# A two-part transformer stack on one core: loops written out, and the dense work around the delta rule's pair products cut into quarters and moved

### Which function is being tuned?

```python
decay_mat = jnp.exp(jnp.where(causal, gc[..., :, None] - gc[..., None, :], -jnp.inf))
m = jnp.where(strict, jnp.einsum('bnhid,bnhjd->bnhij', k_beta, k) * decay_mat, 0.0)
t_inv = lax.linalg.triangular_solve(eye + m, ...)          # (I + M)^-1
w = t_inv @ (k_beta * jnp.exp(gc)[..., None]);  u = t_inv @ v_beta
qk = jnp.einsum('bnhid,bnhjd->bnhij', q, k) * decay_mat
...
g_fox, g_mla, g_dn = jnp.split(jax.nn.sigmoid(gate_logits + b_gate), N_BRANCH, axis=-1)
return (g_fox * y_fox + g_mla * y_mla + g_dn * y_dn) @ w_out
```

### What was edited?

Three things. Every `Fori` over layers becomes a Python loop, so that both layers of each block stand in the program and waits are on constants. In the mixer the projection of z (second unit) and of the first gates is cut into quarters of four matmuls (`part`), and these stand between the steps of `spread`, `decay`, `kk` and `qk`, each now a step per half; the mask and the row sums of `decay` are a step of their own (`pairs`). And the convolution is three steps for q, k and v, taken earlier; the first inverse (`inv`) moves ahead of `qk` on DVE, and `level1` between the first two branch products. The products themselves stay the same.

```diff
-             + one("conv0") + lin("uq", 0, 1) + one("conv1") + lin("uq", 2, 3) + lin("uk", 0, 1)
-             + lin("uv", 0, 1) + one("qrot0", "conv2") + lin("dz", 0) + one("scores4", "conv3") + lin("dz", 1)
-             + one("scores5", "soft4", "ga0", "l2_0", "gb0", "turn4", "soft5", "scores6", "spread0", "ga1", "values4",
-                   "turn5", "soft6", "scores7", "natural0", "gb1", "values5", "turn6", "soft7", "decay0", "values6",
-                   "turn7", "kk0", "values7", "qk0", "gate0", "gate1")
-             + one("bp0", "bp1", "level1_0", "bv0", "bv1", "ga2") + [("level", 1)] + one("gb2", "gate2") + [("level", 2)]
...
+             + lin("uk", 0, 1) + one("siluv0") + lin("uv", 0, 1) + one("qrot0", "l2_0") + lin("dz", 0))
+    order += (one("scores4") + dz(0) + one("scores5", "soft4") + dz(1) + one("spread0") + dz(2) + one("spread1", "turn4", "soft5",
+                                                                                                  "natural0", "natural1")
+              + dz(3) + [("evac", ("dz", 1))] + one("scores6", "values4") + gate(0, 0, 1) + one("pairs0") + gate(0, 1, 2)
+              + one("decay0", "turn5", "soft6") + gate(0, 2, 3) + one("pairs1") + gate(0, 3, 4)
+              + one("decay1") + gate(1, 0, 1) + one("scores7", "kk0", "values5") + gate(1, 1, 2) + one("turn6", "kk1", "soft7", "values6")
+              + gate(1, 2, 3) + one("turn7", "inv0", "qk0") + gate(1, 3, 4) + one("qk1", "values7", "gate0", "gate1")
+              + branch(0, 0, 2) + one("level1_0") + branch(1, 0, 2) + one("bv0", "bv1") + [("level", 1)])
+    for s, fill in ((2, gate(2, 0, 2)), (3, gate(2, 2, 4) + one("gate2")), (4, gate(3, 0, 2)), (5, gate(3, 2, 4) + one("gate3"))):
+        order += fill + [("level", s)]
+    order += one("br2", "wu0", "br3")
...
+            def dense_part(c, name, i, part, first, end):
+                u, bank = unit(c, name, i, part)
+                w = group(c, name, i)
+                dst = lin[:, bank, :] if first else free_unit(c, u)
+                for quarter in range(first, end):
+                    m, k0 = quarter // 2, 4 * (quarter % 2)
+                    for kt in range(k0, k0 + 4):
+                        col = kt * 512 + (2 * part + m) * P
+                        mm = pe.matmul(dst[:, m * T:m * T + T], w[:, col:col + P], act[:, kt, :], start=(kt == 0),
+                                       stop=(kt == KD - 1), skip_group_check=True)
+                if end == 4:
+                    mm.then_inc(lin_ready.handle, 1)
...
-            with pe.Fori(0, DEPTH) as l:
+            for l in range(DEPTH):
                 c = Place("one", l)
...
-            def level1(c):
-                ve.drain()
+            def first_inverse(c):
                 level_mask(0)
                 ve.drain()
                 ve.tensor_tensor(all_mats(inv_t), ident.unsqueeze(1).to_broadcast([P, 16, P]), all_mats(b_m),
                                  ALU.subtract).then_inc(level_made.handle, 1)
-                ve.drain()
+
+            def level1(c):
                 level_mask(1).then_inc(level_made.handle, 1)
```

More of the change, by code:

```diff
@@ L142, in one, with dz, gate, branch @@
         return [(n[:-1].removesuffix("_"), int(n[-1])) for n in names]
+    def dz(quarter):
+        return [("part", ("dz", 0, 1, quarter, quarter + 1))]
+    def gate(i, first, end):
+        return [("part", ("gate", i // 2, i % 2, first, end))]
+    def branch(i, first, end):
+        return [("bp", (i, first, end))]
     order = (one("norm1") + lin("lat", 0, 1) + lin("fq", 0) + one("latnorm0", "rows0") + lin("fq", 1)
@@ L151, in one_order @@
-             + one("scores5", "soft4", "ga0", "l2_0", "gb0", "turn4", "soft5", "scores6", "spread0", "ga1", "values4",
-                   "turn5", "soft6", "scores7", "natural0", "gb1", "values5", "turn6", "soft7", "decay0", "values6",
-                   "turn7", "kk0", "values7", "qk0", "gate0", "gate1")
-             + one("bp0", "bp1", "level1_0", "bv0", "bv1", "ga2") + [("level", 1)] + one("gb2", "gate2") + [("level", 2)]
-             + one("ga3") + [("level", 3)] + one("gb3", "gate3") + [("level", 4)] + one("br2") + [("level", 5)]
@@ L156, in one_order @@
-             + one("br3") + [("wu", 0)] + one("ga4"))
-    fill = [one("gb4", "gate4"), one("ga5"), one("gb5", "gate5"), one("br4"), one("br5"), one("ga6"), one("gb6", "gate6"),
-            one("ga7")]
+             + one("values0", "turn1", "soft2", "scores3") + lin("dk", 0) + one("values1", "turn2", "soft3", "convq0", "convq1", "convq2", "convq3")
+             + lin("dk", 1) + one("values2", "turn3", "krot0", "convk0", "convk1", "convk2", "convk3")
+             + lin("dv", 0) + one("values3", "siluqk0", "squares0")
@@ new lines, in one_order @@
+             + lin("dv", 1) + one("convv0", "convv1") + lin("uq", 0, 1) + one("convv2", "convv3") + lin("uq", 2, 3)
+             + lin("uk", 0, 1) + one("siluv0") + lin("uv", 0, 1) + one("qrot0", "l2_0") + lin("dz", 0))
[6 more added lines that the diff above has]
+              + branch(0, 0, 2) + one("level1_0") + branch(1, 0, 2) + one("bv0", "bv1") + [("level", 1)])
@@ L159, in one_order @@
+    for s, fill in ((2, gate(2, 0, 2)), (3, gate(2, 2, 4) + one("gate2")), (4, gate(3, 0, 2)), (5, gate(3, 2, 4) + one("gate3"))):
+        order += fill + [("level", s)]
+    order += one("br2", "wu0", "br3")
+    fill = [gate(4, 0, 2), gate(4, 2, 4) + one("gate4"), gate(5, 0, 2), gate(5, 2, 4) + one("gate5"), one("br4"), one("br5"),
+            gate(6, 0, 2), gate(6, 2, 4)]
     for c in range(CHUNKS):
         order += [("scan_v", c)] + fill[2 * c] + [("scan_s", c)] + fill[2 * c + 1]
-    order += one("onorm0", "gb7", "gate7", "br6", "br7")
@@ L162, in one_order @@
-    for g in (8, 10):
-        order += [("ga", g), ("gb", g), ("gate", g), ("ga", g + 1), ("gb", g + 1), ("gate", g + 1), ("br", g), ("br", g + 1)]
+    order += one("onorm0", "gate6") + gate(7, 0, 4) + one("gate7", "br6", "br7")
+    for i in (8, 10):
+        order += gate(i, 0, 4) + [("gate", i)] + gate(i + 1, 0, 4) + [("gate", i + 1), ("br", i), ("br", i + 1)]
     return order + [("out", i) for i in range(4)]
@@ L194 @@
 TWO, CTX, KV = two_order(True), two_order(False), two_order(False, False)
-SPOTS_OF = {"l2": 2, "spread": 2, "natural": 2, "decay": 2, "kk": 2, "qk": 2, "level1": 2, "wu": 2,
-            "rot": 2}
-NO_SPOT = ("lin", "gate", "ga", "gb", "br", "bp", "bv", "out", "conv", "squares", "soft", "rows", "norm", "final", "early", "gsum", "gmul")
+SPOTS_OF = {"l2": 2, "level1": 2, "wu": 2, "rot": 2}
+NO_SPOT = ("lin", "part", "evac", "gate", "br", "bp", "bv", "out", "convq", "convk", "convv", "siluqk", "siluv", "decay", "inv", "squares", "soft", "rows", "norm", "final", "early", "gsum", "gmul")
 def spots(order):
@@ L412, in build @@
         rows_done = signal("rows_done", one=1)
-        conv_done = signal("conv_done", one=1)
+        conv_done = signal("conv_done", one=2)
         l2_made = signal("delta_qk_normed", one=1)
@@ L601, in _ @@
                 else:
-                    with sp.Fori(0, turns) as l:
+                    for l in range(turns):
                         for n in range(len(groups)):
@@ L628, in _ @@
             pool.dma_start(vec[:, :], vec1[0]).then_inc(vec_here.handle, 16)
-            with pool.Fori(0, DEPTH - 1) as l:
+            for l in range(DEPTH - 1):
                 pool.wait_ge(*normed.at(Place("one", l), 3 * KD))
@@ L951, in l2 @@
                     mm.then_inc(spot_ready.handle, 1)
-            def spread(c):
-                for j, (r, n, k) in enumerate(((ROWB, H, 1), (ROWA, ROWS, 4))):
-                    banks = free_spot(c, ("spread", 0), j)
-                    for p in range(PAIRS):
-                        mm = pe.matmul(banks[:, p // 2, p % 2 * T:p % 2 * T + T],
-                                       cst[r:r + n, C_PAIR + p * P:C_PAIR + p * P + P], row[r:r + n, k, :],
-                                       start=True, stop=True)
-                    mm.then_inc(spot_ready.handle, 1)
@@ L963, in natural @@
[L963 to L1006, removed]
+            def spread(c, j):
+                r, n, k = ((ROWB, H, 1), (ROWA, ROWS, 4))[j]
+                banks = free_spot(c, ("spread", j))
+                for p in range(PAIRS):
+                    mm = pe.matmul(banks[:, p // 2, p % 2 * T:p % 2 * T + T],
+                                   cst[r:r + n, C_PAIR + p * P:C_PAIR + p * P + P], row[r:r + n, k, :],
+                                   start=True, stop=True)
+                mm.then_inc(spot_ready.handle, 1)
@@ new lines, in natural @@
+            def natural(c, j):
+                if j == 0:
+                    pe.wait_ge(*l2_made.at(c, 1))
+                banks = free_spot(c, ("natural", j))
+                for t in range(TT):
+                    for p in range(PAIRS):
+                        mm = pe.matmul(banks[:, t, p * P:p * P + P],
+                                       qkv[:, 4 + 4 * j + p, t * P:t * P + P], ident,
```

(134 more changed lines are left out.)

2 lines of the change are left out of this document (removed).

### Where does the old version spend its time?

How to read it: one execution, slowest core, us unless ns; L and a number is a source line. 1 busy time by engine, 2 the same in 40 slices (tenths; PEclk the granted TensorE clock), 3 DMA queues, 4 the chain that set the end, 5 groups by cost and what they waited for, 6 DMA issues and landing times.

```text
span 2748.8 us, 50990 instructions
## 1 busy us (share of the span) xinstructions
PE 2659.9 (97%) x20834; PEld 2422.0 (88%) x20834; DVE 1452.3 (53%) x2421; ACT 549.4 (20%) x1141; POOL 8.5 (0%) x19
## 2 busy tenths in 40 slices
PE   7999999999999999999999999899997999998999
PEld 6999778988999999787988999769996689966999
DVE  6664255324775676235521676346652566625665
ACT  2111132111111111124120111231113321024111
POOL 0000000000000000000000000000000000000000
PEclk9999999999999999999999999999999999999999
DMA  6654321135555655331125565323433134432342
GB/s 255 222 204 173 112 108 47 49 136 205 198 216 204 229 197 203 147 116 61 47 77 214 198 227 211 137 100 138 163 144 153 68 127 181 156 131 83 129 179 108
DMA packets 50173, 416.10 MB, mean 151 GB/s; under 512 B 4016, under 2 KB 4272, under 8 KB 29584
## 3 DMA queue, kind: packets, MB, share of 16 engines
q1 hardware_dynamic: 49344, 409.34, 40.5%
q0 software_dynamic: 592, 3.41, 0.3%
HBM read 411.69 MB, written 1.05 MB: 150 GB/s over the span
## 4 chain that ended last, share of the span: by engine, by line
PE 94%; DVE 3%; ACT 1%; issue 1%; DVEq 1%; DMA 0%; ACTq 0%; SPq 0%
PE units L730 30%; PE spots L730 22%; PE units L679 20%; PE spots L1011 4%; PE units L1122 2%; PE spots L710 2%; PE units L1165 1%; PE units L1258 1%; PE units L816 1%; PE units L809 1%; PE spots L1199 1%; PE spots L1180 1%; PE spots L1189 1%; PE units L1161 1%; PE spots L885 0%
## 5 line engine op out<-in xcount | busy, mean ns | idle before, releaser
L679 PE MATMUL units<-normed,weights 128*128 128x256 f32 x1888 | 427.4, 385 | 15.8 <-ACT normed L1326 9.7
L679 PEld LDWEIGHTS units<-normed,weights 128*128 128x128 f32 x1888 | 360.1, 193 | 75.0 <-issue 13.6
L730 PE MATMUL units<-normed,weights 128*128 128x128 f32 x2176 | 272.1, 279 | 12.8 <-DVE normed L1700 6.6
L730 PEld LDWEIGHTS units<-normed,weights 128*128 128x128 f32 x2176 | 258.3, 194 | 18.5 <-DVE normed L1700 7.7
L730 PE MATMUL spots<-normed,weights 128*128 128x128 f32 x2176 | 267.7, 277 | 0.0
L730 PEld LDWEIGHTS spots<-normed,weights 128*128 128x128 f32 x2176 | 256.7, 194 | 0.0
L1326 ACT ACTIVATE mla_q_rope<-units 128x256 f32<-128x256 f32 (+1 forms) x248 | 95.2, 387 | 542.2 <-PE units L730 501.0
L1834 DVE TENSOR_TENSOR delta_new_values<-spots,mla_q_rope 128x256 f32<-128x256 f32 x116 | 49.2, 424 | 267.6 <-PE spots L730 267.6
L730 PE MATMUL units<-hidden,weights 128*128 128x128 f32 x1472 | 180.9, 276 | 0.0
L730 PE MATMUL spots<-hidden,weights 128*128 128x128 f32 x1472 | 180.1, 275 | 0.0
L730 PEld LDWEIGHTS units<-hidden,weights 128*128 128x128 f32 x1472 | 172.0, 192 | 1.6 <-issue 1.6
(11 more groups left out here) (332 smaller groups left out, 3610.2 us busy)
## 6 DMA issues: line engine op xcount, KB each, us to landing
weights<-stream SPq DMA_DIRECT2D x140, 2048.0 KB, 7.7
values_mla_qk_mla_values<-stream SPq DMA_DIRECT2D x24, 2048.0 KB, 8.3
weights<-stream SPq DMA_DIRECT2D x46, 1024.0 KB, 5.0
weights<-stream SPq DMA_DIRECT2D x16, 768.0 KB, 5.1
constants<-consts SPq DMA_DIRECT2D x1, 1094.5 KB, 8.2
residual<-x_in SPq DMA_DIRECT2D x1, 1024.0 KB, 4.9
weights<-stream SPq DMA_DIRECT2D x4, 256.0 KB, 4.9
conv_in<-ctx_in POOLq DMA_DIRECT2D x1, 1024.0 KB, 8.5
```

Source lines behind the costliest of these rows:

```text
L679: mm = pe.matmul(dst, w[:, kt * width + col:kt * width + col + P], rhs[:, kt, :], start=(kt == 0), stop=(kt == k - 1))
L730: mm = pe.matmul(dst[:, m * P:m * P + P], weights[:, m, kt, :], moving(kt), start=(first and m == 0 and kt == 0), stop=(kt == n - 1), skip ...
```

### How fast was the old version?

| quantity | value |
|---|---|
| time, median of 3 runs | 2753.75 us (2750.43 to 2755.87) |
| the profiled execution, its time and its span | 2750.6 us, span 2748.8 us |
| PE busy (matmul) | 2659.9 us, 97% of the span |
| DVE busy | 1452.3 us, 53% |
| ACT busy | 549.4 us, 20% |
| mean granted TensorE clock | 0.988 of full speed |
| instructions | 50990 |
| instruction fetch, two queues | 2.80 MB and 0.54 MB |
| chain that ended last | PE 94%, DVE 3%, ACT 1%, issue 1% |

### Faster or slower?

Change in run time: -0.37%.

The changed kernel takes 2743.47 us (median of 6 runs, 2742.11 to 2745.48) against 2753.65 us before (6 runs, 2750.43 to 2758.74): 10.2 us less, a ratio of 0.9963 with a 95% interval of 0.9953 to 0.9973. The profiled executions lie closer together, 2744.63 and 2750.6 us, since that of before was among its shortest and that of after among its longest; the traces therefore show 6.0 us of the 10.2.

What follows compares the result with a forecast made beforehand. The prediction took TensorE, busy 97% of the span, to bound the kernel. Its terms, -10 (clock) - 3.5 (loops) - 2.7 (old wait) + 4 (new waits), summed to -12.2 us, so 2741.5 us, range 2733 to 2753.

Steps and rivals of the forecast that it cites:

- new waits: Mixer: DVE makes the first inverse before `qk` and the next level has no half gate ahead; 2 us per layer, 4 us.
- The loops: Start of the second layer in both blocks: written-out layers remove the loop turns' idle time, 2.5 and 1 us off.
- Fetch: Whole kernel: instruction fetch should not grow from 3.34 MB, since loop turns are already fetched anew.
- The clock: First-block layers, `decay`, `kk`, `qk`: half clock loses 5 us per layer; keeping it up saves 10 us, three chances in five.
- A quarter: Between the mixer's 16-row work: four full 128x256 matmuls, a quarter of 3.62 us, 0.9 us.
- The wait of 1.36 us: Mixer, both layers: TensorE's wait for the branch product's eviction goes, 2.7 us off.
- the earlier first inverse: Mixer: DVE makes the first inverse before `qk`; part of the 2 us per layer put on added waits.
- the level behind it: Mixer: the level after the first inverse has no half gate ahead; part of the 2 us per layer of added waits.
- the banks that `pairs` holds: Slower case: clock falls anyway, TensorE waits 6 us per layer for DVE and longer-held banks, 2759.6 us; slower had chance 0.11.

### Why the prediction came out near, and for the wrong reason

The forecast was 2741.5 us, and 2743.47 us was measured, 10.2 us less than before. The main cause of the measured outcome is the loops: with them written out and the old order kept, the kernel took 2741.37 us, 11.3 us less than before. The new order with the loops kept took 2750.57 us, 2.1 us less. Together they give 10.2, not 13.4. The traces show a wait in which the two meet (told under the new waits), though the intervals are wide enough for the two gains simply to add.

**The loops, predicted at 3.5 us.** This is the step that failed most. Two rows at the start of a loop's second turn were read rightly as idle time, but the 3.45 us that VectorE stood at the second block's second layer were called mostly hidden behind the norm and put at 1 us. In truth TensorE's own turn of its loop stood beside it, and TensorE was idle for 5.4 us; the trace named ScalarE's normed tile as what released TensorE, though in a kernel with VectorE's loop alone written out that tile was ready 3.3 us earlier and TensorE still began no sooner. The two turns cover each other: with TensorE's loop alone written out the kernel gained 2.9 us, with VectorE's alone nothing, with both 7.7 us. The idle time also had a price that the prediction left out: half clock followed it. Idle time there fell from 5.4 to 2.2 us, yet the stretch shrank by 5.9 us, from 38.60 to 32.69. In the first block 1.5 us were left of the 2.5 predicted (231.15 to 229.61 us with the loops alone), and not as predicted: the wait of 2.84 us went, but others grew, for VectorE's sums from 1.2 to 2.2 us and for a weight load to 1.9, so that TensorE's idle time in that stretch went from 4.28 to 4.39 us. What was left is half clock that no longer followed the wait. The traced executions, 2750.6 and 2744.76 us, show 5.8 of the 11.3 us; the rest lies between executions that were not traced, and where it arises is not shown.

**Fetch, predicted not to grow.** Right: 3.34 MB of instructions became 3.11. But the argument that loop turns fetch their code anew was used only for the amount. It also pointed at the price: in the kernel before, TensorE's branch lasts 6.08 us where its second loop turns, with a packet of code under way for about 1.0 us of it.

**The clock, predicted at 10 us with three chances in five.** Quarters of dense products between the narrow ones were to keep TensorE's clock up. That held: with the new order and the loops kept, the granted clock stays at 1.00 through the whole mixer, where 10 us per layer had been at 1.2 instead of 2.4 GHz. The size did not, since the prediction took the products to be equally long in any order. Cut apart they take 3.7 us more per layer at full clock (an estimated 274.7 us before, 278.4 now). By the starts in the traces, about 1.1 us of it is `spread` (which spreads rows over the partitions), 0.8 the attention scores, 1.2 the dense products and 0.9 the decay and pair products. Part of that was overlap, as the kernel before shows on TensorE:

```profile
404.88 0.38 PE L898 MATMUL spots<-mla_k_rope,mla_q_rope 32*128 32x128 f32 x2
404.91 0.48 PE L958 MATMUL spots<-rows,constants 8*128 8x256 f32 x1
```

Score products over 32 rows and `spread` products over 8 start 0.03 us apart and run beside each other; a dense quarter between the two steps ends that. The two groups of `spread` overlapped as well: fourteen of their records took 2.43 us, and with a quarter between the groups eight take 1.99. So 5 us of clock per layer became 1 us of gain.

**A quarter, predicted at 0.9 us.** Wrong by half: the row of 3.62 us was half a unit, eight matmuls in sixteen records, so a quarter should be 1.8 us, and it takes 1.99. Between the 16-row groups of about 2 us the dense work is thus about half of the time, where the odds for the clock took a third.

**The wait of 1.36 us and new waits, predicted at -2.7 and +4 us.** The old wait, of a branch product for VectorE, went; the idle time in the mixer rose from 1.36 us per layer to 3.28 and 2.79. But neither the earlier first inverse, nor the level behind it, nor the banks that `pairs` holds, all named in the prediction, made the main new wait. It is 2.3 us in both layers, for the gate sigmoid ahead of the first branch product, with a table load of 1.28 us in its way, and 3 us of half clock behind it. With the last attention values taken one quarter earlier both vanished, the mixer lost 4.05 us per layer, and the kernel took 2738.27 us. With the loops kept, that table load went ahead in idle time and the wait was 0.94 us: this is where the two parts of the change meet.

So the forecast came near by luck: two terms missed in opposite directions and nearly cancelled. The loops brought 11.3 us where 3.5 were predicted, 7.8 us more. Everything else was predicted to take off 8.7 us (10 of clock, 2.7 of the old wait, less 4 of new ones) and added 1.1 (10.2 measured against 11.3 from the loops alone), 9.8 us less. The total came out 2.0 us short.

### What carries over to other kernels?

Where a hardware loop has a long body, look at every engine that turns it: the turns can run side by side, so that taking one away shows little, and the releaser that the profile names may have been ready long before (here 3.3 us). Filling narrow products with dense ones can hold the clock, but count what the narrow ones lose when they no longer run beside each other. When a step is moved ahead of another engine's first use of a function, see where the table load lands: a wait that comes before the load put its 1.28 us on the path here.

### What did the runs show of the hardware that was not expected?

- A loop turn cost microseconds on two engines and hardly anything on a third. At the second block's turn VectorE stood 3.45 us (4.48 with TensorE's loop alone written out) and TensorE 5.40 (5.36 with VectorE's alone), while ScalarE's sequencer took 0.23 us from its branch to its next instruction. TensorE's branch lasts 6.08 us where it is taken and 0.08 us where it is not. One instruction packet of each engine's queue moves while it stands, and is gone once that engine's loop is written out; it took about 1.5 us for VectorE and 1.0 us for TensorE. The Trainium skill, "Runtime: NRT & Kernel Launch", section "Instruction fetch mechanics", says that a taken branch to code outside the fetched window makes the engine wait for a fetch; the trace agrees for these two engines. What the rest of the time goes to, and why TensorE stands longer, was not tried.
- The table load ahead of the gate sigmoid took 1.28 us with the changed order, whether the loops were kept or written out; written out, the sigmoid began 0.02 us behind it. The Trainium skill, "ScalarE: Activation LUTs", section "What ACT_TABLE_LOAD costs", gives about 1283 ns for the load, and with a drain of about 1380 ns some 2.66 us for a switch; the trace agrees on the load but shows no such drain between it and the sigmoid, and the measurement decides. The load began at 437.42 us, in idle time, with the loops kept and at 441.51 us, on the path, with them written out; the two kernels differ in the loops alone, and so in whether waits come from registers or constants.
- The clock did not fall while quarters of dense work stood between the 16-row and 64-row products. In the changed kernel's mixer it fell only behind 2.32 us of idle time; with the same products and 0.94 us of idle time it stayed at 1.00.
